# A decoder step for one Trainium2 core: the products of the cached keys run on GpSimd beside the memory attention and no longer beside the prompt attention

## The chip, the cores and the metric

The kernel runs on one core of one Trainium2 chip, as one launch. The metric is the time of one execution in device microseconds (us). Before the change three executions gave a median of 3589.09 us, between 3586.22 and 3598.66 us.

## What is computed

One inference step of a layer with three groups of heads. From one RMSNorm and one input projection come the queries, keys and values of a forgetting attention (6 heads of 64), the input of a state-space group, the queries of a memory attention (4 heads of 64), and gates. It is done for a prompt of 4096 tokens and for 8 new tokens (samples), each with 1024 earlier keys in a paged cache. Cut to what matters here:

```
# prompt: 4096 tokens
q, k, v, log_f, ga, u, gs, qm, gm = in_projection(xp, g_norm[l], w_in[l], b_f[l])
fox_o = fox_prompt(q, k, v, log_f)                    # causal attention with forget gates, 6 heads
ssm_y, h_last = s5_scan(u, h0, *ssm_params)
mk, mv = memory_kv(mem_prompt, g_mem[l], w_mem_kv[l])
mem_o = memory_attend(qm, mk, mv)                     # 4 heads over 256 memory tokens
xp = out_projection(xp, fox_o, ga, ssm_y, gs, w_glu[l], b_glu[l], mem_o, gm, w_out[l])
# samples: 8 new tokens, each with 1024 cached keys in 8 pages of 128
k_past = cache_k[l, page_table].reshape(dec_b, past_len, N_FOX_HEADS, HEAD_DIM)
fox_o = fox_sample(q, k, v, log_f, k_past, v_past, lf_past)
```

The work that is moved is the product of each sample's query with its cached keys: for 8 samples, 8 pages, 128 keys and 6 heads, the sum over 64 numbers of `q * k_past`.

## The kernel before

The program is a row of stages. Each stage is one block in which every engine has its own instruction stream, and at a block's end all five engines meet: each drains, and none begins the next block before the last has come. The stages are: input projection, forget gates, prompt attention (`fox_prompt`), memory attention (`memory_prompt`), state space (`ssm`), the samples' attention (`sample_attend`) and the output projection (`mix_out`). Nothing crosses a block's end but what lies in SBUF or DRAM, so a stage lasts as long as its slowest engine, and the program's time is the sum of the stages.

Each engine's order within a stage is written out by hand, with semaphores between engines.

**`fox_prompt`** loops over 6 heads; a head has 8 blocks of 512 queries, and 36 steps of four score tiles. TensorE makes a first pass of cheaper scores whose maxima VectorE takes (L1074), then the scores (L1336, L1337); ScalarE takes the exponential (L1206); TensorE multiplies by the values (L1288). VectorE also adds the exponentials in pairs in SBUF (L1108, L1109), splits the queries in two parts (L1055, L1057, L1058), writes the keys (L1064) and normalizes (L1087, L1089, L1096). After each block of 512 queries SyncE issues the store of the result (`mix_t<-og`, L949, two issues per block), which makes a mark in time: 8 per head. GpSimd (POOL here) takes no part in this loop. In this stage it first builds the constants of the state space (`ssm_c.tables`, its operations have the helper's lines L285 and L294), and then runs `Past.work`.

**`Past.work`** (L1669 to L1715) is all on POOL. It loads the page table and the first sample's query, broadcast over the partitions, then goes over 8 samples and, in each, over 4 chunks of 2 pages, with two chunk buffers. In each chunk it multiplies a 128x768 tile by the query (L1688) and halves the sums six times (L1701, widths 384 to 12; the last writes `past_qk`), waiting for itself between any two; then it reads two page numbers and issues the loads of the chunk after the next (L1679, 192 KB each). In the last chunk of a sample it also issues the load of the next sample's query (L1696). So there are 32 chunks, 32 products, 192 halving additions, 64 page loads, 8 query loads and one load of the page table. The buffers are `gp` and `st_big`, which the state-space constants no longer need then. The result, `past_qk`, is first read in `sample_attend`.

**`memory_prompt`** normalizes 256 memory tokens, projects them to keys and values, and then goes over 8 blocks of 512 queries in 4 tiles of 128, so 32 tiles. A tile is a chain: scores on TensorE (L1597), the maxima on VectorE (L1502), four exponentials with their totals on ScalarE (L1561), the reciprocal (L1510) and four multiplications `mem_pn<-mem_p,mem_rtot` on VectorE (L1514), transposes on TensorE (L1613), and their copy to SBUF on VectorE (L1522). Every fourth tile is followed by the product with the values (L1624) and the gating (L1538). On POOL this stage has one small operation (L1471), the root of the norm.

The lines that the change touches follow.

Of the kernel before, what the change touches and what calls it, by code (L numbers as in the profile page):

```python
# [35 lines left out]
P = 128  # L36
# [3 lines left out]
NF, WF = 6, 384  # L40
# [757 lines left out]
            pe.transpose(c.bank[2][0:NF * NT - P, 0:P], negc[:, P:NF * NT], c.ident[:]).then_inc(pe_step, 1)  # L798


def fox_prompt(nc, c, k_out, v_out, ssm_c, a, past):

# [61 lines left out]
    with ExitStack() as s:  # L866
        def sb(name, shape, dt=F32):
            return s.enter_context(nc.sbuf_tensor(name, shape, dt))
# [15 lines left out]
        p = sb("p", [P, PS, 512])  # L884
# [127 lines left out]
        @block.gpsimd  # L1012
        def _(pool):
            pool.memset(kone[HD:HD + 2, :].bitcast(F32), 1.0).then_inc(ones_set, 1)
            pool.wait_ge(ones_set, 1)
            pool.memset(qlo[HD:HD + 2, :, :].bitcast(F32), 0.0).then_inc(ones_set, 1)
            pool.wait_ge(ones_set, 2)
            pool.memset(qone[HD:HD + 2, :, :].bitcast(F32), 1.0).then_inc(ones_set, 1)
            pool.wait_ge(ones_set, 3)

            pool.memset(qone[HD:HD + 1, :, :].bitcast(F32), 0.0).then_inc(ones_set, 1)
            pool.wait_ge(ones_set, 4)

            pool.memset(zero[:], 0.0).then_inc(w_set, 1)
            pool.memset(sel[:], 0.0).then_inc(w_set, 1)
            pool.wait_ge(w_set, 2)
            for g in range(4):
                pool.memset(sel[32 * g:32 * g + 1, :], 1.0).then_inc(w_set, 1)
                pool.wait_ge(w_set, 3 + g)
            for r in range(2):  # L1030
                pool.tensor_copy(halves[HD * r:HD * (r + 1), :], c.ident[HD * r:HD * (r + 1), HD * r:HD * (r + 1)]).then_inc(w_set, 1)
                pool.wait_ge(w_set, 7 + r)
            ssm_c.tables(pool, c)
            k_buf = ssm_c.gp[:, 0:2, 0:past.CP * WF].rearrange("p j (n w) -> p j n w", n=past.CP)
            past.work(nc, pool, a, c, k_buf, ssm_c.big[:].rearrange("p g w -> p (g w)")[:, 0:WF])

        @block.vector
        def _(dve):
# [358 lines left out]
            fold(NF, -1)  # L1397


def memory_prompt(nc, c, mem, g_mem, w_kv, mk_out, mv_out):  # L1400


    NB = T // 512
# [2 lines left out]
    with ExitStack() as s:  # L1406
        def sb(name, shape, dt=F32):
            return s.enter_context(nc.sbuf_tensor(name, shape, dt))

        def sem(name):  # L1410
            return s.enter_context(nc.semaphore(name))

        x = sb("mem_x", [P, MT, D])
        w = sb("mem_w", [P, KD, 2 * WM])
# [9 lines left out]
        p = sb("mem_p", [P, 2, NM, NMEM])  # L1424
        pn = sb("mem_pn", [P, 2, NM, NMEM])
        pt = sb("mem_pt", [P, 2, NM, MT, 512])
        og = sb("mem_og", [P, 2, NHP, 512])
        loaded, step, powed, pe1 = sem("mem_loaded"), sem("mem_step"), sem("mem_powed"), sem("mem_pe")
        q_in = [sem("mem_q_in0"), sem("mem_q_in1")]
        s_done, max_done, exp_done, norm_done, tr_done, pt_done = (  # L1430
# [11 lines left out]
        @block.sync  # L1442
        def _(sp):
            with nc.allow_non_contiguous_dma(reason="1024 gains"):
                sp.dma_start(gm[:], g_mem.rearrange("o (k p) -> p (o k)", p=P)).then_inc(loaded, 16)
            sp.dma_start(x[:], mem.rearrange("o (t p) d -> p (o t) d", p=P)).then_inc(loaded, 16)
            sp.dma_start(w[:], w_kv.rearrange("o (k p) n -> p (o k) n", p=P)).then_inc(loaded, 16)

            def load(i, j):
                sp.dma_start(q[:, j], q_v[2 * i + j]).then_inc(q_in[j], 16)  # L1450
                sp.dma_start(gate[:, j], g_v[2 * i + j]).then_inc(q_in[j], 16)

            def store(i, j):

                sp.wait_ge(og_done, at(2 * NHP, i, NHP * (j + 1)))
                sp.sem_inc(turn, 1)
                sp.dma_start(m_v[2 * i + j], og[:, j]).then_inc(o_stored[j], 16)

            load(0, 0)
            load(0, 1)  # L1460
            with sp.Fori(0, NB // 2 - 1) as i:
                for j in range(2):
                    store(i, j)
                    load(i + 1, j)
            for j in range(2):
                store(NB // 2 - 1, j)

        @block.gpsimd
        def _(pool):
            pool.wait_ge(step, MT + 1)  # L1470
            pool.tensor_tensor(rstd[:], rin[:], c.minus_half[:, 0:MT], ALU.pow).then_inc(powed, 1)  # L1471

        @block.vector
        def _(dve):
# [983 lines left out]
def build(nc, a, o):  # L2458

    c = Core()  # L2460

    def scratch(name, shape):
        return nc.dram_tensor(name, shape, F32).ap()

    c.q_t = scratch("q_t", (WF, T))
    c.qm_t = scratch("qm_t", (WM, T))
    c.gate_t = scratch("gate_t", (D, T))
    c.mix_t = scratch("mix_t", (D, T))
    c.u_ft = scratch("u_ft", (WS, STEP, NCH))
    c.y_ft = scratch("y_ft", (WS, STEP, NCH))  # L2470
    c.negc_rows = scratch("negc_rows", (NF, T))
    c.ssm_gp = scratch("ssm_consts", (G, P, GPW))
    c.zs = scratch("z_sample", (8, DIN))
    c.ys_t = scratch("ys_t", (WS, 8))
    with ExitStack() as s:
        def sb(name, shape, dt=F32):
            return s.enter_context(nc.sbuf_tensor(name, shape, dt))

        c.ident, c.identb = sb("ident", [P, P]), sb("identb", [P, P], BF16)
        c.upper, c.lower_strict = sb("upper", [P, P]), sb("lower_strict", [P, P])  # L2480
        c.mask_kq, c.mask_qk = sb("mask_kq", [P, P], BF16), sb("mask_qk", [P, P], BF16)
        c.ones = sb("ones", [P, P])
        c.minus_half = sb("minus_half", [P, 8])
        c.flogit = sb("flogit", [P, T // P + 1, NF])
        c.negc = sb("negc", [P, NF, T // P])
        c.lfs = sb("lf_sample", [8, NF])
        c.mix_s = sb("mix_s", [P, KD, 8])
        c.bank = [s.enter_context(nc.psum_tensor(f"bank{i}", [P, 512], F32)) for i in range(8)]
        setup_constants(nc, c)
        past = Past(nc, s, a)  # L2490
        with nc.cleanup_on_exit(), ExitStack() as s2:
            ssm_c = SsmConstants(nc, s2)
            project_prompt(nc, c, a["x_prompt"], a["w_in"], a["g_norm"], o["k_prompt"], o["v_prompt"], ssm_c, a, o)
            forget_gates(nc, c, a["b_f"], o["logf_prompt"], o["logf_sample"])
            fox_prompt(nc, c, o["k_prompt"], o["v_prompt"], ssm_c, a, past)
        memory_prompt(nc, c, a["mem_prompt"], a["g_mem"], a["w_mem_kv"], o["memk_prompt"], o["memv_prompt"])
        with nc.cleanup_on_exit(), ExitStack() as s2:
            past.place_values(nc, s2)
            ssm(nc, c, a, o["ssm_prompt"], o["ssm_sample"], past)
            sample_attend(nc, c, a, past)  # L2500
        mix_out(nc, c, a, o["y_prompt"], o["y_sample"])
# [28 lines left out]
```

## Time and profile before

| | us |
|---|---|
| median of 3 executions | 3589.09 |
| lowest, highest | 3586.22, 3598.66 |
| the profiled execution, its own time | 3596.01 |
| its span, from first to last instruction | 3594.4 |
| prompt attention, POOL's `Past.work` in it | 1682.45 to 1976.73 of the span |
| end of the prompt attention's block | 2578.5 |
| memory attention's block | 2579.55 to 2801.0 |

All times below are us from the start of that span. PE is TensorE's matrix engine, PEld its weight loads, DVE is VectorE, ACT is ScalarE, POOL is GpSimd, SP is SyncE; a letter q behind an engine's name means its sequencer. A bank is a PSUM tile. A view that lists instructions in order of time merges neighbours of one kind, so that "x5" is five of them, whose common stretch is given.

### The profile page before, as it was taken

The numbers are of one execution on the slowest core, as the hardware profiler recorded it, in microseconds if no ns is written. First come the engines' busy times: TensorE is split into PE (matmuls) and PEld (weight loads), VectorE is DVE, ScalarE is ACT, GpSimd is POOL, SyncE is SP. The second block draws the span as 40 slices with busy tenths as digits, with TensorE's granted clock in tenths as the row PEclk, the third lists the DMA queues.
The fourth block names the chain that finished last, engine by engine and source line by source line (L and its number), as shares of the span: only waits on it lengthen the run. The fifth ranks groups of instructions, "written<-read, shape, count | busy, mean of one in ns | idle before, by whom it ended". The sixth has DMA issues, their size and how long they took to land. (4 is left out here: it accounts for less than half of the span.)

```text
span 3594.4 us, 46097 instructions
## 1 busy us (share of the span) xinstructions
PE 3225.9 (90%) x14828; PEld 2109.9 (59%) x14828; DVE 2030.9 (57%) x3161; ACT 966.8 (27%) x1840; POOL 682.1 (19%) x1267
## 2 busy tenths in 40 slices
PE   7999999999994998989998999999677896489998
PEld 6888888888872444444444444444244553267776
DVE  5334434443314887878888868777267465433342
ACT  1111111111111344343343444444233111022120
POOL 0000000000005777777667000000000000000000
PEclk9999999999995999999999999999887797699999
DMA  5535544553324112113223020010111675234432
GB/s 179 162 123 168 171 142 142 177 161 123 130 62 73 55 52 77 54 54 89 70 70 81 19 46 21 23 27 5 62 59 59 172 225 166 93 128 152 140 103 77
DMA packets 321160, 358.70 MB, mean 100 GB/s; under 512 B 152428, under 2 KB 253524, under 8 KB 320924
## 3 DMA queue, kind: packets, MB, share of 16 engines
q1 hardware_dynamic: 239060, 243.63, 22.9%
q10 hardware_dynamic: 72880, 74.89, 6.4%
q0 software_dynamic: 8992, 37.31, 3.1%
q8 instruction: 123, 2.02, 0.2%
q14 instruction: 105, 0.86, 0.1%
HBM read 256.04 MB, written 99.61 MB: 99 GB/s over the span
## 5 line engine op out<-in xcount | busy, mean ns | idle before, releaser
L1206 ACT ACTIVATE p<-bank,ncol 128x512 f32<-128x512 f32 (+1 forms) x864 | 543.3, 653 | 800.5 <-PE bank L1337 498.1
L1074 DVE TENSOR_REDUCE pm<-bank 128x1 f32<-128x512 f32 (+2 forms) x864 | 526.1, 640 | 190.4 <-PE bank L1268 141.8
L1288 PE MATMUL bank<-p,v_tok 128*64 128x512 f32 (+2 forms) x1728 | 428.1, 602 | 0.0
L1336 PE MATMUL bank<-qhi,kst 128*128 128x512 f32 (+1 forms) x864 | 385.1, 446 | 41.1 <-ACT p L1206 35.0
L616 PE MATMUL bank<-xhi,whi 128*128 128x512 f32 x1024 | 409.7, 400 | 2.8 <-DVE xlo L552 1.8
L616 PE MATMUL bank<-xhi,wlo 128*128 128x512 f32 x1024 | 404.5, 395 | 0.0
L616 PE MATMUL bank<-xlo,whi 128*128 128x512 f32 x1024 | 403.4, 394 | 0.0
L1268 PE MATMUL bank<-kone,qone 66*128 66x512 f32 (+2 forms) x864 | 345.6, 420 | 54.3 <-DVE pm L1074 26.9
L1337 PE MATMUL bank<-qlo,kone 66*128 66x512 f32 (+1 forms) x864 | 334.1, 387 | 0.0
L1109 DVE TENSOR_TENSOR p_pairs<-p 128x512 f32<-128x512 f32 (+2 forms) x432 | 301.6, 730 | 53.5 <-PE bank L1308 49.0
L1336 PEld LDWEIGHTS bank<-qhi,kst 128*128 128x128 f32 x864 | 165.6, 192 | 267.8 <-issue 145.6
L514 DVE CAST whi<-wraw 128x3072 fp32r<-128x3072 f32 (+2 forms) x64 | 104.3, 1629 | 376.3 <-PE bank L616 280.6
L1268 PEld LDWEIGHTS bank<-kone,qone 66*128 66x128 f32 x864 | 170.5, 200 | 121.0 <-DVE pm L1074 64.5
L1288 PEld LDWEIGHTS bank<-p,v_tok 128*64 128x64 f32 x1728 | 122.0, 143 | 180.5 <-issue 130.8
L616 PEld LDWEIGHTS bank<-xhi,whi 128*128 128x128 f32 x1024 | 192.8, 188 | 45.6 <-issue 2.8
L616 PEld LDWEIGHTS bank<-xhi,wlo 128*128 128x128 f32 x1024 | 192.8, 188 | 45.2
L616 PEld LDWEIGHTS bank<-xlo,whi 128*128 128x128 f32 x1024 | 193.4, 189 | 42.7
L2432 PE MATMUL bank<-wo_hi,mx_hi 128*128 128x512 f32 x512 | 205.8, 402 | 0.8 <-DVE wo_raw L2352 0.8
L2432 PE MATMUL bank<-wo_hi,mx_lo 128*128 128x512 f32 x512 | 203.0, 397 | 0.0
L2432 PE MATMUL bank<-wo_lo,mx_hi 128*128 128x512 f32 x512 | 203.0, 396 | 0.0
L516 DVE TENSOR_TENSOR wlo<-wraw,whi 128x3072 fp32r<-128x3072 f32 (+2 forms) x64 | 198.3, 3099 | 2.2
L683 ACT ACTIVATE fstage<-bank 128x512 f32<-128x512 f32 x104 | 62.3, 599 | 456.6 <-PE bank L616 456.5
(398 smaller groups left out, 4762.3 us busy)
## 6 DMA issues: line engine op xcount, KB each, us to landing
wraw<-in_w_in SPq DMA_DIRECT2D x40, 1536.0 KB, 6.7
ssm_consts<-gp POOLq DMA_DIRECT2D x6, 3080.0 KB, 10.8
x_tok<-in_x_prompt SPq DMA_DIRECT2D x32, 512.0 KB, 5.4
wraw<-in_w_in SPq DMA_DIRECT2D x16, 1024.0 KB, 5.8
gate_t<-fstage ACTq DMA_DIRECT2D x64, 256.0 KB, 2.2
mx_x<-in_x_prompt SPq DMA_DIRECT2D x32, 512.0 KB, 3.2
out_y_prompt<-mx_xo ACTq DMA_DIRECT2D x32, 512.0 KB, 2.7
wraw<-in_w_in SPq DMA_DIRECT2D x8, 1560.0 KB, 8.5
```

Of the source, the lines that this page charges most:

```text
L514: dve.tensor_copy(hi, raw).then_inc(whi_done, 1)
L516: dve.tensor_tensor(wlo[:, slot, :, 0:w], raw, hi.bitcast(F32), ALU.subtract).then_inc(wlo_done, 1)
L616: mm = pe.matmul(dst, lhsT, rhs, start=(k == 0 and ws is whi and xs is xhi), stop=(k == KD - 1 and ws is wlo))
L683: act.activation(out, bank[:], ACT.Silu if scale is None else ACT.Copy, scale=1.0 if scale is None else scale).then_inc(evac_done, 1)
L1074: dve.tensor_reduce(pm[:, b % 2, r, ch:ch + 1], c.bank[XB + n % NPRE][:, 0:w], AX.X, ALU.max).then_inc(pre_max, 1)
L1109: dve.tensor_tensor(out[:, q1:512], p[:, n % PS, q1:512], p[:, (n + 1) % PS, q1:512], ALU.add).then_inc(paired, 1)
L1206: act.activation(p[:, n % PS, q0:512], c.bank[n % SB][:, q0:512], ACT.Exp, bias=ncol[:, KG * r + i:KG * r + i + 1]).then_inc(ex, 1)
L1268: mm = pe.matmul(bank[:, 0:w], qone[:, b % QS, q], kone[:, 512 * ch:512 * ch + w], start=True, stop=True)
L1288: pe.matmul(c.bank[OB][rows, q0:512], v[:, KG * r + i, :], p[:, (n0 + i) % PS, q0:512], start=(r == 0 and q0 == 0), stop=(r == b and i >= ...
L1336: pe.matmul(bank[:, q0:512], kst[:, j * P:(j + 1) * P], qhi[:, b % QS, q0:512], start=True, stop=False)
L1337: mm = pe.matmul(bank[:, q0:512], kone[:, j * P:(j + 1) * P], qlo[:, b % QS, q0:512], start=False, stop=True)
L2432: mm = pe.matmul(c.bank[4 + 2 * (t % 2) + h][:], ms_[:, j, k, t * P:(t + 1) * P], ws_[:, k, 512 * h:512 * (h + 1)], start=(k == 0 and ws_ ...
```

## The change

`Past.work` is called in `memory_prompt`, on POOL, after the one small operation that POOL has there, and no longer in `fox_prompt`. Since the buffers `gp` and `st_big` are gone by then, the memory stage gets two tiles of its own, `past_k` (6 KB per partition) and `past_q` (1.5 KB). The code of `Past.work` is as it was. The other lines only pass the arguments.

```
-def fox_prompt(nc, c, k_out, v_out, ssm_c, a, past):
+def fox_prompt(nc, c, k_out, v_out, ssm_c, a):
...
             ssm_c.tables(pool, c)
-            k_buf = ssm_c.gp[:, 0:2, 0:past.CP * WF].rearrange("p j (n w) -> p j n w", n=past.CP)
-            past.work(nc, pool, a, c, k_buf, ssm_c.big[:].rearrange("p g w -> p (g w)")[:, 0:WF])
...
-def memory_prompt(nc, c, mem, g_mem, w_kv, mk_out, mv_out):
+def memory_prompt(nc, c, mem, g_mem, w_kv, mk_out, mv_out, a, past):
...
+        past_k, past_q = sb("past_k", [P, 2, past.CP, WF]), sb("past_q", [P, WF])
...
             pool.wait_ge(step, MT + 1)
             pool.tensor_tensor(rstd[:], rin[:], c.minus_half[:, 0:MT], ALU.pow).then_inc(powed, 1)
+            past.work(nc, pool, a, c, past_k[:], past_q[:])
```

What `Past.work` does in a chunk (unchanged; `PER` is 7, `SUMS` is 6, `CP` is 2, `NCK` is 4):

```
pool.wait_ge(self.k_in[ch % 2], 16 * CP * (NCK // 2 * b + ch // 2 + 1))
pool.tensor_tensor(k, k, q_buf.unsqueeze(1).to_broadcast([P, CP, WF]), ALU.mult).then_inc(self.summed, 1)
w = HD
kv = k.rearrange("p n (h d) -> p n h d", d=HD)
for m in range(self.SUMS):
    w //= 2
    pool.wait_ge(self.summed, n0 + m + 1)
...
    pool.tensor_tensor(out, kv[:, :, :, 0:w], kv[:, :, :, w:2 * w], ALU.add).then_inc(self.summed, 1)
if ch + 2 < NCK or not last:
    pool.wait_ge(self.summed, n0 + PER)
    pool.sem_inc(self.turn, 1)
    load(b + (ch + 2) // NCK, (ch + 2) % NCK)
```

On POOL, at the start of the moved work, this is what stands in a row in the two programs. L374 and L375 end the state-space constants, L2491 lies between the two stages, and `mem_rstd` is the memory stage's one operation; the lines of the changed program are one or two numbers off those of the program before.

```order
 L375 DMA ssm_consts<-gp 128x4x1540
+L866 UNCONDITIONAL_BRANCH
+L2491 ISA x2
+L1467 UNCONDITIONAL_BRANCH
+L1470 TENSOR_TENSOR mem_rstd<-mem_rin,minus_half 128x2
 L1707 DMA pages<-in_page_table 1x16x4
-L1708 DMA st_big<-z_sample 128x384
```

The page table's load, and all that follows it, now stands behind the end of the prompt attention's block and behind `mem_rstd`.

The end of the moved work on POOL, in the program before:

```order
1093 L1701 TENSOR_TENSOR past_qk<-gp 128x12
1094 L866 UNCONDITIONAL_BRANCH
1095 L2491 ISA x2
1096 L1468 UNCONDITIONAL_BRANCH
1097 L1471 TENSOR_TENSOR mem_rstd<-mem_rin,minus_half 128x2
1098 L1406 UNCONDITIONAL_BRANCH
1099 L1795 UNCONDITIONAL_BRANCH
1100 L1797 MEMSET ssm_us 8x512
```

And in the changed program, at the same place:

```order
1093 L1701 TENSOR_TENSOR past_k<-past_k 128x12x16
1094 L1701 TENSOR_TENSOR past_k<-past_k 128x12x8
1095 L1701 TENSOR_TENSOR past_k<-past_k 128x12x4
1096 L1701 TENSOR_TENSOR past_k<-past_k 128x12x2
1097 L1701 TENSOR_TENSOR past_qk<-past_k 128x12
1098 L1404 UNCONDITIONAL_BRANCH
1099 L1795 UNCONDITIONAL_BRANCH
1100 L1797 MEMSET ssm_us 8x512
```

The last product's sum was followed by the rest of the prompt attention; now it is the last that POOL does before the end of the memory attention's block, and the state space's first instruction (`ssm_us`) stands behind it. The instructions of all other engines are the same, in the same order.

## Rows read from the trace of the kernel before

**Rows 1.** The page: busy us and share of the span of each engine.

```profile
PE 3225.9 (90%) x14828; PEld 2109.9 (59%) x14828; DVE 2030.9 (57%) x3161; ACT 966.8 (27%) x1840; POOL 682.1 (19%) x1267
```

**Rows 2.** End of the memory attention's block by engine: sequencer instruction, duration ns, start us.

```profile
L1406 POOLq DRAIN  x1: 844/844/844, 2594.7 to 2594.7; - x1
...
L1406 DVEq DRAIN  x1: 730/730/730, 2797.0 to 2797.0; - x1
...
L1406 ACTq COMPARE_BRANCH  x1: 38/38/38, 2800.6 to 2800.6; - x1
...
L1406 SPq EVENT_SEMAPHORE  x1: 17/17/17, 2801.0 to 2801.0; - x1
```

**Rows 3.** POOL in order of time: `Past.work` begins (start us, length us).

```profile
1682.45 0.56 POOL L1707 DMA_DIRECT2D pages<-in_page_table  x1 [11.30 <-DMA ssm_consts<-gp]
...
1690.28 1.83 POOL L1688 TENSOR_TENSOR gp<-gp,st_big 128x768 f32<-128x768 f32 x1 [0.16 <-DMA gp<-in_cache_k]
```

**Rows 4.** POOL in order of time: two late chunks, the last addition, and `mem_rstd`.

```profile
1939.36 1.83 POOL L1688 TENSOR_TENSOR gp<-gp,st_big 128x768 f32<-128x768 f32 x1
...
1948.99 1.85 POOL L1688 TENSOR_TENSOR gp<-gp,st_big 128x768 f32<-128x768 f32 x1
...
1957.21 1.86 POOL L1688 TENSOR_TENSOR gp<-gp,st_big 128x768 f32<-128x768 f32 x1
...
1976.52 0.21 POOL L1701 TENSOR_TENSOR past_qk<-gp 128x12 f32<-128x12 f32 x1 [0.18 <-POOL gp L1701]
2594.72 0.74 POOL L1471 TENSOR_TENSOR mem_rstd<-mem_rin,minus_half 128x2 f32<-128x2 f32 x1 [617.99 <-DVE mem_rin L1483]
```

**Rows 5.** Where POOL ends the prompt attention's block (sequencer, ns, start us).

```profile
L866 POOLq DRAIN  x1: 6516/6516/6516, 1976.9 to 1976.9; - x1
```

**Rows 6.** The first and the last mark used: stores of finished query blocks, SP.

```profile
1675.96 3.04 SPq L949 DMA_DIRECT2D mix_t<-og  x2
...
2375.95 1.16 SPq L949 DMA_DIRECT2D mix_t<-og  x2
```

**Rows 7.** Stretches between marks: length, busy us of each engine, PE clock, DMA share.

```profile
1676.00:1929.35 253.35, 229.12 (x1045) 109.71 (x1045) 205.48 (x314) 100.87 (x168) 168.39 (x245) 0.95 0.29 81
1929.35:1982.72 53.37, 49.70 (x231) 24.88 (x231) 45.41 (x77) 19.72 (x33) 34.62 (x53) 0.94 0.23 62
2155.04:2203.60 48.56, 46.39 (x230) 23.43 (x230) 41.87 (x77) 19.73 (x33) 0.00 (x0) 1.00 0.09 22
2155.04:2375.95 220.91, 214.59 (x1047) 106.64 (x1046) 169.54 (x315) 101.91 (x168) 0.00 (x0) 0.99 0.10 25
```

**Rows 8.** DVE by line and shape, 1690 to 1977: busy us, mean ns.

```profile
L1074 DVE TENSOR_REDUCE pm<-bank 128x1 f32<-128x512 f32 x142 | 92.4, 682 | 30.0 <-PE bank L1268 28.0 <-PE bank L1271 0.9
L1109 DVE TENSOR_TENSOR p_pairs<-p 128x512 f32<-128x512 f32 x62 | 57.9, 975 | 4.1 <-PE bank L1308 4.0
...
L1108 DVE COPY p_pairs<-p 128x128 f32<-128x128 f32 x18 | 13.8, 765 | 0.0
```

**Rows 9.** The same, 1990 to 2277.

```profile
L1074 DVE TENSOR_REDUCE pm<-bank 128x1 f32<-128x512 f32 x168 | 110.6, 685 | 33.5 <-PE bank L1268 30.2 <-PE bank L1271 0.9
L1109 DVE TENSOR_TENSOR p_pairs<-p 128x512 f32<-128x512 f32 x74 | 47.4, 683 | 6.6 <-PE bank L1308 6.5
...
L1108 DVE COPY p_pairs<-p 128x128 f32<-128x128 f32 x20 | 4.3, 216 | 0.0
```

**Rows 10.** The memory stage's DVE normalization, all 128 (line view, 2603 to 2801).

```profile
L1514 DVE TENSOR_SCALAR mem_pn<-mem_p,mem_rtot 128x256 f32<-128x256 f32 x128 | 36.5, 349 | 1.4
```

**Rows 11.** POOL's page loads, all 64: ns min, median, max.

```profile
L1679 POOL DMA_DIRECT2D gp<-in_cache_k x64: 548/560/653, 1685.8 to 1965.1; - x64
...
  issue: 65.2, 64
```

**Rows 12.** Most of the memory stage; the state space's first 20 us; columns as in rows 7.

```profile
2619.00:2791.00 172.00, 122.73 (x626) 72.89 (x628) 130.14 (x303) 65.37 (x256) 0.00 (x0) 0.77 0.18 61
...
2800.00:2820.00 20.00, 10.82 (x43) 9.31 (x44) 2.46 (x14) 0.78 (x2) 0.51 (x1) 0.50 0.84 197
```

More of the change, by code:

```diff
@@ L2494, in build @@
             forget_gates(nc, c, a["b_f"], o["logf_prompt"], o["logf_sample"])
-            fox_prompt(nc, c, o["k_prompt"], o["v_prompt"], ssm_c, a, past)
-        memory_prompt(nc, c, a["mem_prompt"], a["g_mem"], a["w_mem_kv"], o["memk_prompt"], o["memv_prompt"])
+            fox_prompt(nc, c, o["k_prompt"], o["v_prompt"], ssm_c, a)
+        memory_prompt(nc, c, a["mem_prompt"], a["g_mem"], a["w_mem_kv"], o["memk_prompt"], o["memv_prompt"], a, past)
         with nc.cleanup_on_exit(), ExitStack() as s2:
```

## The prediction, made before the changed kernel ran

> **What bounds the kernel now.** I read the page first [rows 1]: PE is busy in 90% of the span and POOL in 19%, so the change moves work of an engine with much room. That is not the question, though. The stages are walled off from each other by the block ends, so what counts is which engine comes last in each of the two stages, and what POOL does to its neighbours while it runs.
>
> So I looked second at the memory attention's block end [rows 2]. POOL begins to drain at 2594.7, since its one operation is done; DVE, which works in a chain with PE and ACT, at 2797.0; ACT, which waits for the last stores, at 2800.6; the next block is entered at 2801.0. POOL is idle for 206 us of this 221 us stage.
>
> Third, how long POOL's moved work takes: in order of time it begins at 1682.45, its first product stands at 1690.28 [rows 3], and the last addition ends at 1976.52 + 0.21 = 1976.73 [rows 4]. That is 7.83 us of loads ahead and 286.45 us for the 32 chunks, 294.3 us in all. It does not fit into the 206 us that are free. In the prompt attention it does: that block ends 600 us after POOL is done.
>
> Fourth, what POOL costs the prompt attention while it runs there. The stores of finished query blocks are marks at the same place in each head [rows 6]. From the first mark of one head to the first of the next is 253.35 us with POOL at work, and 220.91 us with POOL idle; the next piece of a head, two query blocks and some, is 53.37 against 48.56 us [rows 7]. PE's granted clock is 0.95 and 0.94 with POOL and 0.99 and 1.00 without, and PE is busy in 229 of 253 us in place of 215 of 221: PE waits more, it has no more to do. Who keeps it waiting stands in the lines of DVE [rows 8, 9]. Maxima taken from PSUM last the same with POOL and without (682 and 685 ns). The pair additions, with two inputs from SBUF, last 975 against 683 ns, and the copies from SBUF to SBUF 765 against 216. So POOL's work delays just those DVE instructions that work from SBUF, and DVE passes the delay on to ACT and PE.
>
> **The change, part by part.**
>
> *Prompt attention, gain.* The marks at 1676.0 and 1982.72 enclose POOL's 294.3 us. That stretch is 253.35 + 53.37 = 306.72 us; the same stretch of a head without POOL is 220.91 + 48.56 = 269.47 us [rows 7]. The gain is 37.2 us. POOL has nothing else in this stage after 1682, so this part is clean. The state-space constants, POOL's work ahead of it, stay, with what they cost.
>
> The Trainium skill (SBUF — State Buffer, Who interferes with whom) says that DVE and GpSimd share a pair of SBUF ports as an exclusive lock, which a DVE copy or `tensor_scalar` in a two-port mode and a DVE operation with two SBUF inputs ask for, and a reduction does not. By that rule, the three kinds of rows agree.
>
> By DVE's rows alone the gain would be the sum of its waits, 62 x 0.292 + 18 x 0.549 = 28 us for the two largest groups; the marks measure the whole directly, and I use 37.2.
>
> *Memory stage, cost.* POOL can begin when `mem_rstd` is done, 2594.72 + 0.74 = 2595.46 [rows 4]. The loads ahead of the first product take 7.83 us as before [rows 3], so the first product is at 2603.3. Then 32 chunks. Between how much?
> - Upper end: as measured beside the prompt attention, 286.4 us.
> - Lower end: with no delay from DVE. The quickest chunks are those at 1939.36 to 1948.99, 9.63 us with the load of a query, and 1948.99 to 1957.21, 8.22 us without [rows 4]. 7 x 9.63 + 23 x 8.22 + the last two, which load nothing, at about 5.5 = 267 us; I take 269, because 8.22 is from the last sample, which is written out, and not from the loop.
> - Which: in the memory stage the DVE instructions that could delay POOL are the 128 `mem_pn` multiplications from SBUF to SBUF, 36.5 us [rows 10], or 13% of some 280 us. Beside the prompt attention the pair additions and the copies alone are 47.4 + 4.3 us when undisturbed, 18% of 287 us [rows 9]. So some 0.7 of the 17.4 us between the ends, or a little less, since smaller DVE groups from SBUF come on top there: 280 us.
>
> The last addition then ends at 2603.3 + 280 = 2883.3. At the end of the prompt attention's block POOL's drain after this same work lasted 6.5 us, from 1976.9 [rows 5], where it was 0.84 us behind `mem_rstd` [rows 2]. I can't see what it waits for; there it was hidden under 600 us of other work. The same instructions stand before it now, so I take it whole: 6.5, with 0.2 before it and 0.4 for the meeting of the engines (ACT's 2800.6 to 2801.0). State space begins at 2890.4 in place of 2801.0: 89.4 us later, counted in the old times.
>
> *DVE's chain in the memory stage.* The `mem_pn` multiplications stand on the chain of every tile, and will now be delayed as the copies were: 128 x 0.549 = 70 us at most by that row. The chain would end at 2797.7 + 70 = 2868, with 3.3 for the store 2871. That is under POOL's 2883 and costs nothing. Its cover is 12 to 19 us.
>
> *Downstream.* PE will be idle some 90 us longer at the wall. Its clock in the first 20 us of the state space is at half already, 1.2 GHz [rows 12], so there is nothing more to lose. The page loads (64 of 192 KB) leave a stretch with a DMA share of 0.29 [rows 7] and join one with 0.18 [rows 12], and each is issued a chunk, some 8 us, before its use. `past_qk` is read a stage later. All zero.
>
> *Sum.* -37.2 + 89.4 = +52.2 us. The profiled execution (3596.0 by its own time, span 3594.4) was 6.9 us over the median; I put the difference on the median: 3589.1 + 52.2 = 3641 us.
>
> **The rivals.**
>
> *DVE's chain and POOL hold each other up, and the stage is longer than either sum.* For it: four `mem_pn` stand back to back, and each may find a POOL instruction under way and hold the next one up. If each of the 128 holds POOL for its full 0.349 us, the chunks take 269 + 45 = 314 us in place of 280, and the total is 3641 + 34 = 3675. Against it: beside the prompt attention at least 51.7 us of such DVE work cost POOL 17 us, not 52. Half of it, 3645 to 3662, is likelier.
>
> *Loads starve.* POOL issues its loads itself, and DVE may keep it from doing so. If each of the 64 waits for one run of four `mem_pn`, four times 0.285 us, it is 64 x 1.14 = 73 us more, 3714. Against it: all 64 issues lasted between 548 and 653 ns among many SBUF to SBUF copies of DVE [rows 8, 11]. The Trainium skill (SBUF — State Buffer, two separate sides) warns of this: a DMA issued by GpSimd can't write its descriptors while DVE is in a two-port mode, about 620 ns alone and 3100 overlapped. The row does not bear it out for this program.
>
> *The prompt attention does not give the time back,* because PE, ACT and the first pass take its place as the bound. Then it is 3589 + 89 = 3678; half of it, 3660. Against it: heads without POOL ran at 220.91 us in this same execution.
>
> *No slower than before.* The moved work runs quicker here. POOL's chunk has 2.0 us of idle before its two load issues (65.2 us in 64 gaps [rows 11]), part of it waits for its own additions. If these gaps closed and DVE delayed nothing, the chunks would take 269 - 65 = 204 us, POOL would end at 2807 + 7, and the total would be 3589 + 13 - 37 = 3565. It decides from 7.1 us per chunk: 2603.3 + 32 x 7.1 + 7.1 is 37 us over 2801. Against it: the quickest chunk is 8.22, and the gaps there are as long as elsewhere, so they are POOL's own issue time and not DVE's doing.
>
> **How the numbers follow.** The forecast, POOL last in the memory stage and nearly its own pace, 0.70. Its own range: chunks 269 to 286, drain 0.1 to 6.5 us: 3623 to 3648. Holding each other up, 0.15 (3645 to 3675). Prompt attention gives back half or less, 0.06. Starved loads, 0.03. Not slower, 0.04, of which 0.01 falls within 0.3%. The remaining 0.02 is a cost I haven't seen. The range for 8 in 10: 3618 to 3663, which takes the first case with the scatter of the measurement (some 5 us), and half of the second and third. 0.3%, 11 us, is what a measurement of this kernel can tell from no change. Slower 0.95, same 0.02, faster 0.03.
>
> **What would show it.** Heads in the prompt attention from 1682 on at 221 us each, `p_pairs` additions at 683 ns, the block's end 37 us earlier. In the memory stage: POOL's first product 24 us after the block begins, chunk starts 8.2 to 9 us apart, `mem_pn` at 0.7 to 0.9 us in place of 0.35, DVE's last instruction 10 to 30 us before POOL's last, a POOL drain of 6.5 us, and the state space beginning about 311 us after the memory stage in place of 221. It would be wrong if `mem_pn` slowed the chunks beyond 9 us, if DVE were last at the wall, or if the state space lost time at its start.

## The result, and the profile after

The changed kernel takes 3636.99 us (median of 4, 3635.22 to 3642.14) against 3588.0 us for the kernel before (median of 4 beside it, 3586.22 to 3598.66). The ratio is 1.0133 with a 95% interval of 1.011 to 1.0155: slower by 49 us. The forecast was 3641 us, in a range of 3618 to 3663.

The end of the memory attention's block in the changed kernel, by engine (sequencer instruction, duration in ns, start in us), which answers to [rows 2] and [rows 5]:

```profile
L1404 DVEq DRAIN  x1: 730/730/730, 2795.1 to 2795.1; - x1
...
L1404 ACTq COMPARE_BRANCH  x1: 38/38/38, 2798.7 to 2798.7; - x1
...
L1404 POOLq COMPARE_BRANCH  x1: 43/43/43, 2836.5 to 2836.5; - x1
L1404 POOLq DRAIN  x1: 6024/6024/6024, 2836.7 to 2836.7; - x1
L1404 SPq EVENT_SEMAPHORE  x1: 17/17/17, 2842.9 to 2842.9; - x1
```

DVE begins to drain (to wait until its own work is finished, at the block's end) at 2795.1 and ACT is through at 2798.7; then all engines but POOL stand still for 44 us. POOL's last addition ends at 2836.5, its drain takes 6.0 us more, and the state space begins at 2842.9. The prompt attention's block had ended at 2542.0, 36.5 us earlier than before.

The heads of the prompt attention, read between marks as in [rows 7] (length, busy us of each engine, PE clock, DMA share, GB/s). The first row is the head that took 253.35 us with POOL at work:

```profile
1670.76:1892.49 221.73, 215.01 (x1044) 107.09 (x1044) 168.47 (x313) 101.12 (x167) 0.00 (x0) 0.99 0.15 40
...
2119.00:2339.40 220.40, 214.82 (x1048) 106.69 (x1046) 169.72 (x315) 101.61 (x168) 0.00 (x0) 0.99 0.10 25
```

DVE's groups there, 1690 to 1977, answering to [rows 8]: pair additions at 685 ns and copies at 217, where it was 975 and 765.

```profile
L1107 DVE TENSOR_TENSOR p_pairs<-p 128x512 f32<-128x512 f32 x71 | 45.7, 685 | 6.6 <-PE bank L1306 6.5
...
L1106 DVE COPY p_pairs<-p 128x128 f32<-128x128 f32 x22 | 4.8, 217 | 0.0
```

And the memory stage by line and shape (busy us, mean ns, idle before), DVE's normalization from 2566 to 2800, which answers to [rows 10], and POOL's own groups from 2558 to 2840:

```profile
L1514 DVE TENSOR_SCALAR mem_pn<-mem_p,mem_rtot 128x256 f32<-128x256 f32 x128 | 77.3, 665 | 1.4
L1522 DVE COPY mem_pt<-bank 128x512 f32<-128x512 f32 x64 | 41.6, 679 | 2.5 <-PE bank L1613 2.5
```

```profile
L1688 POOL TENSOR_TENSOR past_k<-past_k,past_q 128x768 f32<-128x768 f32 x32 | 58.2, 1820 | 0.5
L1679 POOL DMA_DIRECT2D past_k<-in_cache_k x64 | 35.7, 557 | 66.4 <-issue 66.4
L1701 POOL TENSOR_TENSOR past_k<-past_k 128x384 f32<-128x384 f32 x32 | 31.6, 988 | 2.2
```

`mem_pn` went from 349 to 665 ns. The copy `mem_pt`, which reads PSUM, stayed at 679 (682 before). POOL's instructions have the lengths of the quickest ones before: DVE does not hold POOL up here.

PE in most of the tile loop; the same columns for the kernel before are the first line of [rows 12]:

```profile
2583.00:2790.00 207.00, 138.54 (x610) 75.20 (x612) 169.26 (x301) 64.93 (x256) 137.81 (x221) 0.70 0.32 100
```

For nearly the same number of matmuls (610 here, 626 before) PE is busy 138.5 us in place of 122.7, at a granted clock of 0.70 in place of 0.77. So PE's own instructions take longer too, and not DVE's alone; how much of that lies on the tiles' chain is not shown.

Stage by stage, in us, from one release of the engines to the next (the rows of the block ends, read for each kernel; these are single profiled executions):

| kernel | prompt attention | head with POOL | memory | state space | median | ratio to before |
|---|---|---|---|---|---|---|
| before | 1482.8 | 253.4 | 221.5 | 225.7 | 3588.0 | |
| changed | 1446.4 | 221.7 | 299.9 | 226.1 | 3637.0 | 1.0133 |
| no products | 1456.9 | 222.5 | 219.3 | 228.3 | 3572.4 | 0.9924 |
| half in memory | 1473.0 | 247.9 | 234.9 | 229.3 | 3599.4 | 1.0013 |
| six in state space | 1467.5 | 235.5 | 219.3 | 245.5 | 3594.6 | 0.9986 |
| filler before the drain | 1448.4 | 224.8 | 307.5 | 231.0 | 3651.8 | 1.0157 |
| no page loads | 1474.5 | 251.7 | 217.8 | 223.6 | 3585.8 | 0.9999 |
| loads, tiny products | 1452.9 | 226.6 | 220.2 | 229.2 | 3559.0 | 0.9922 |
| seven in memory | 1459.2 | 230.7 | 263.2 | 226.1 | 3611.9 | 1.0054 |
| ACT normalizes | 1480.2 | 249.5 | 214.4 | 226.5 | 3589.6 | 1.001 |
| half in memory, ACT normalizes | 1466.5 | 246.8 | 216.5 | 226.4 | 3580.8 | 0.9957 |
| 5 memory, 3 state space, ACT | 1453.9 | 224.4 | 216.8 | 240.6 | 3572.6 | 0.993 |
| 5 memory, 3 state space, DVE | 1459.7 | 228.7 | 246.6 | 236.3 | 3603.9 | 1.0026 |
| changed, ACT normalizes | 1457.8 | 225.5 | 298.6 | 227.7 | 3646.5 | 1.014 |

"Head with POOL" is the head whose first mark lies at 1670 to 1680, in which the moved work began in the kernel before. The medians of the rows belong to different runs of the kernel before (its medians there were 3588 to 3598), so ratios are to be compared and not medians. The prompt attention as a whole scatters: the head just before this one, where POOL builds the state-space constants and all kernels are alike, took 245.7 to 256.6 us. So its cost is read from the one head. That head scatters too: it took 249.5 to 253.4 us in the three kernels with all products beside it (before, no page loads, ACT normalizes), and 221.7 to 228.7 in the six with none (changed, no products, filler, both 5 and 3 splits, changed with ACT). The means are 27 us apart. The memory stage without POOL's work and with `mem_pn` on DVE took 217.8 to 221.5 us in five kernels, the state space without it 223.6 to 231.0.

### The profile page after: what moved, and what is told of

It reads as the page before. It is cut to its first block and busy times, and to the rows that moved or that the text cites. A ratio compares the mean times of both kernels' runs of the same rounds, so it can differ in the third digit from the quotient of the medians.

```text
span 3635.3 us, 46098 instructions
## 1 busy us (share of the span) xinstructions
PE 3228.5 (89%) x14828; PEld 2113.0 (58%) x14828; DVE 2026.9 (56%) x3161; ACT 966.8 (27%) x1840; POOL 661.4 (18%) x1267
## 5 line engine op out<-in xcount | busy, mean ns | idle before, releaser
L1286 PE MATMUL bank<-p,v_tok 128*64 128x512 f32 (+2 forms) x1728 | 419.4, 590 | 0.0
L1107 DVE TENSOR_TENSOR p_pairs<-p 128x512 f32<-128x512 f32 (+2 forms) x432 | 282.1, 685 | 54.7 <-PE bank L1306 50.1
```

The lines of the kernel that those rows point to most:

```text
L1107: dve.tensor_tensor(out[:, q1:512], p[:, n % PS, q1:512], p[:, (n + 1) % PS, q1:512], ALU.add).then_inc(paired, 1)
L1286: pe.matmul(c.bank[OB][rows, q0:512], v[:, KG * r + i, :], p[:, (n0 + i) % PS, q0:512], start=(r == 0 and q0 == 0), stop=(r == b and i >= ...
```

## The experiments

### The floor: no products at all

`Past.work` is replaced by the load of the page table and zeros in `past_qk`.

```
-            past.work(nc, pool, a, c, k_buf, ...)
+            pool.dma_start(past.pages[:], a["page_table"]...).then_inc(past.p_in, 16)
+            pool.memset(past.qk[:], 0.0).then_inc(past.summed, 1)
```

> The kernel before without the products of the cached keys: no page of keys is loaded, no product is made, and past_qk is filled with zeros by POOL, so this part of the result is left out. It gives the floor under both kernels. Theory (POOL's instructions delay DVE in the prompt attention): that block ends 36 to 38 us earlier than in the kernel before, the memory stage takes its old 222.5 us, and the median is 3588 - 37 = 3551 us. Rival (the heads got quicker in the changed kernel for another reason, as the tiles that no longer lie in one stage): the block ends less than 20 us earlier, 3568 or more.

The head took 222.5 us, the memory stage 219.3. So without the products the prompt attention runs as in the changed kernel, and the tiles that no longer lie in one stage have no part in it. The ratio of 0.9924 (0.9899 to 0.995) is 27 us, between 18 and 36: less than the 37 expected, though this head was 31 us shorter than the one of before. In the changed kernel the whole block was 36.5 us shorter, in this one 25.9; 5 us of the former lie ahead of the mark at 1676, where the two kernels don't differ. With the 27 us between the heads' means of the table, the saving is nearer to 27 us than to 37. (The old 222.5 us of the expectation are the table's 221.5 with the 1.0 us between the two blocks.)

### Half of the samples in each stage

```
-    def work(self, nc, pool, a, c, k_buf, q_buf):
+    def work(self, nc, pool, a, c, k_buf, q_buf, b0, b1):
...
+            past.work(nc, pool, a, c, k_buf, ..., 0, 4)             # fox_prompt
...
+            past.work(nc, pool, a, c, past_k[:], past_q[:], 4, 8)   # memory_prompt
```

> Samples 0 to 3 beside the prompt attention, 4 to 7 beside the memory attention, so that POOL ends long before the memory stage does (16 chunks, 135 us and 8 of loads). Theory (both stages pay for POOL by DVE's delays, and POOL's being last comes on top in the changed kernel): prompt attention 18 us shorter than in the kernel before; memory stage 20 to 25 us longer, since 134.6 us of the chunks overlap the tiles and the whole overlap cost 35 us; median 3588 to 3597. Rival (only POOL's being last at the wall costs in the memory stage, the delays of mem_pn are absorbed): memory stage within 5 us of 222.5, median 3568 to 3575.

POOL is done well before the wall, and still the memory stage is 13.4 us longer (234.9): `mem_pn` is at 503 ns over the stage. Hidden work was not free, as the theory said, though it cost less than the 20 to 25 us expected. The prompt attention missed the other way: 18 us shorter was expected, the block was 9.8 shorter and the head only 5.5 (247.9). Four samples in that head cost nearly as much as all eight, of which the head holds some 84% of the time; the kernel with ACT and the same half shows it again (246.8). The ratio of 1.0013 (0.9995 to 1.0031) is no gain. `mem_pn` over the stage and the block's end:

```profile
L1516 DVE TENSOR_SCALAR mem_pn<-mem_p,mem_rtot 128x256 f32<-128x256 f32 x128 | 56.4, 503 | 1.4
```

```profile
L1406 POOLq DRAIN  x1: 3002/3002/3002, 2723.1 to 2723.1; - x1
...
L1406 DVEq DRAIN  x1: 730/730/730, 2801.8 to 2801.8; - x1
```

POOL begins its drain 79 us ahead of DVE's.

### Six samples beside the state space

> Samples 0 and 1 beside the prompt attention, 2 to 7 beside the state space, where PE is busy 198 of 236 us and DVE 130. POOL needs about 8 + 24 chunks of 8.65 = 216 us there and is not last. Theory (a delay of DVE costs only where DVE stands on the chain; here PE is nearly the bound, and DVE has room): prompt attention 28 us shorter, state space 0 to 8 us longer, median 3560 to 3570. Rival (DVE's three operations with two SBUF inputs per group, 72 of them, are on the chain and are each delayed by 0.3 us, so the time is only moved): state space 20 us longer or more, median 3580 or more.

The edit is the same division, with 0, 2 in `fox_prompt` and 2, 8 in `ssm`. Measured 0.9986 (0.9969 to 1.0003). The head in the prompt attention fell to 235.5, but the state space rose from 225.7 to 245.5, so the rival held (it asked for 20 us or more): DVE's delays were on the chain there too. The lines in this kernel and then in the kernel before:

```profile
L1847 DVE TENSOR_TENSOR ssm_cg<-ssm_turns,ssm_vs 128x512 f32<-128x512 f32 x24 | 32.1, 1337 | 0.8
...
L1836 DVE TENSOR_TENSOR ssm_vc<-bank,ssm_turns 128x512 f32<-128x512 f32 x24 | 16.5, 687 | 18.6 <-issue 15.8 <-PE bank L1939 2.8
```

```profile
L1844 DVE TENSOR_TENSOR ssm_cg<-ssm_turns,ssm_vs 128x512 f32<-128x512 f32 x24 | 16.6, 693 | 0.8
...
L1833 DVE TENSOR_TENSOR ssm_vc<-bank,ssm_turns 128x512 f32<-128x512 f32 x24 | 16.6, 691 | 39.2 <-issue 34.4 <-PE bank L1936 4.8
```

With both inputs from SBUF this operation nearly doubled, from 693 to 1337 ns, and the other two of the group rose from 685 and 692 to 957 and 911; with one input from PSUM it stayed (691 and 687). I had read PE's 198 busy us of 236 as room for DVE; the chain of a group runs through DVE whatever its share.

### What the drain is

Sixteen memsets of POOL behind the last product, each waiting for the one before.

```
+            for i in range(16):
+                pool.memset(past_q[:], 0.0).then_inc(past.summed, 1)
+                pool.wait_ge(past.summed, 225 + i)
```

> The changed kernel with 16 small memsets of 0.5 us on POOL behind the last product, each waiting for the one before, some 9 us in all. It asks what POOL's drain of 6.0 us at the memory stage's end is. If it is a fixed price of the drain, the drain stays at 6 us and the median grows by 9 to 3646. If it is the end of something that runs beside POOL's instructions (the loads that it issued), the drain shrinks to 0.6 us and the median grows by 3 to 4 us, to 3641.

```profile
L1404 POOLq DRAIN  x1: 6024/6024/6024, 2845.7 to 2845.7; - x1
```

The drain is 6.024 us, as without the filler, and the memory stage is 7.6 us longer (307.5). So it is a price of the drain itself and not the end of something under way while POOL works.

### Products without loads, loads without products

Both in the kernel before. The first leaves out 60 of 64 page loads, with the reads of their page numbers and the wait in each chunk, so that POOL multiplies what is in its buffers. The second cuts each product and addition to one column per page or head, two to twelve numbers per partition, so most of each product is left out.

```
-                    load(b + (ch + 2) // NCK, (ch + 2) % NCK)                    # first
...
-                pool.tensor_tensor(k, k, q_buf.unsqueeze(1).to_broadcast([P, CP, WF]), ALU.mult)   # second
+                pool.tensor_tensor(k[:, :, 0:1], k[:, :, 0:1], ..., ALU.mult)
```

> The kernel before (all products beside the prompt attention), but only the first two chunks of keys are loaded; the other 60 page loads are left out, so POOL multiplies what is in its buffers and the sample's result is not that of the reference. The 224 products and additions stay. Theory (the products' reads and writes of SBUF delay DVE): about 30 us of delay stay, the heads with POOL are as long per product as before, median within 6 us of the kernel before. Rival (issuing and landing the page loads is what disturbs the prompt attention): most of the delay goes, median 20 us or more under the kernel before. POOL's drain behind the work: 0.6 to 1.4 us if it goes with the number of loads issued (6 us for 72, 3 us for 36), 6 us if it goes with the products.

> The kernel before with all 64 page loads, and each product and addition cut to one column per page or head (about 0.2 us each in place of 0.2 to 1.8), so most of the products is left out. Theory: the delay of the prompt attention goes with the time in which POOL holds SBUF, which falls from 4.5 to about 1.5 us per chunk: a third of 30 us is left, median 15 to 25 us under the kernel before. Rival (loads disturb): as in the kernel before, within 6 us. Drain: 6 us if it goes with the loads.

Without loads the head stayed at 251.7 us, the ratio is 0.9999 (0.9981 to 1.0017), and DVE's pair additions lasted 1179 ns, more than the 975 of [rows 8]. With the loads and tiny products the head took 226.6, the ratio is 0.9922 (0.9895 to 0.995), and the additions were undisturbed (the same group in the one kernel, 1690 to 1890, and in the other, 1690 to 1870):

```profile
L1109 DVE TENSOR_TENSOR p_pairs<-p 128x512 f32<-128x512 f32 x47 | 53.5, 1179 | 4.2 <-PE bank L1308 4.1
```

```profile
L1109 DVE TENSOR_TENSOR p_pairs<-p 128x512 f32<-128x512 f32 x49 | 31.5, 685 | 6.6 <-PE bank L1308 6.5
```

So the loads do no measurable harm, and the delay comes from the long products and additions. I had expected a third of it to stay with seven short operations per chunk. None can be told from scatter: 226.6 us lies among the heads without products (221.7 to 228.7), and the ratio is that of the kernel without products. The drains, by the same view, in the first and the second:

```profile
L866 POOLq DRAIN  x1: 1612/1612/1612, 1891.6 to 1891.6; - x1
```

```profile
L866 POOLq DRAIN  x1: 6516/6516/6516, 1873.9 to 1873.9; - x1
```

The drain goes with the loads that POOL issued in the block: 79 of them in the kernel before (6 of constants, the page table, 8 queries, 64 pages) at 6.516 us, 73 in the changed kernel at 6.024, 36 in half of it at 3.002, and 19 without page loads at 1.612. That is 82 to 85 ns for each. With 6 or 7 DMAs in the block it was 0.56 to 0.63 us. It isn't the drain's only price: POOL's drain at the program's end took 1.4 us with 9, and the one behind `mem_rstd` 0.84 with none.

### Seven samples in the memory stage

> One sample beside the prompt attention, seven beside the memory attention. Theory (POOL is last at the wall at 33.7 us per sample plus 0.75 of drain): memory stage 299.9 - 34.5 = 265.4 us, DVE's chain done some 15 us earlier than POOL; prompt attention 3 to 6 us longer than in the changed kernel; median 3610 to 3625. Rival (DVE's chain is nearly the bound, and the two hold each other up): memory stage above 275 us.

The prompt attention was 12.8 us longer than in the changed kernel where 3 to 6 were expected (9 in the head, 230.7). The memory stage took 263.2 us, 36.7 less than with eight (34.5 expected, to 265.4), and the ratio was 1.0054 (1.0035 to 1.0072). Here DVE began its last drain at 2807.5 and POOL its own at 2813.8: the two nearly meet (6 us where 15 were expected), and still the stage ends by POOL's count.

### Who is delayed: mem_pn on ACT

```
             def normalize(i, j, t):
                 dve.reciprocal(rtot[:, t % 2, :], tot[:, t % 2, :]).then_inc(r_done, 1)
-                for h in range(NM):
-                    dve.tensor_scalar(pn[:, t % 2, h, :], p[:, t % 2, h, :], rtot[:, t % 2, h:h + 1], None, ALU.mult)
...
+                        for h in range(NM):                       # on ACT, behind the tile's exponentials
+                            act.activation(pn[:, t % 2, h, :], p[:, t % 2, h, :], ACT.Copy, scale=rtot[:, t % 2, h:h + 1])
```

> The kernel before, but in the memory stage the 128 multiplications mem_pn are made by ACT (a copy with a scale per row) and no longer by DVE, whose other operations there read PSUM. No POOL work in this stage. It is the control of the next run, in which half of the products stand beside it. Both theories: ACT's time per tile grows from 2.7 to 4.6 us of busy time and is on the chain; memory stage 221.5 us plus 0 to 30.

> Samples 0 to 3 beside the prompt attention and 4 to 7 beside the memory attention, as in the second run, and the 128 multiplications mem_pn on ACT, as in the eighth. DVE then works in the tiles from PSUM alone. Theory (what POOL costs a hidden stage is the delay of DVE instructions that work from SBUF to SBUF): the memory stage takes what the control took, 214.4 us, within 3 us, where the same half of the products cost it 13 to 15 us with mem_pn on DVE. Rival (POOL's work slows the tiles in another way, by loads or by PE's clock): 225 us or more.

The control took 214.4 us in the memory stage, 7 less than with DVE, where 0 to 30 more was expected. I read this as ACT adding less to a tile's chain than DVE's freed time gives back, which no run shows by itself. In the tile loop PE's granted clock was 0.87 in place of 0.76, but PE was busy 124.5 us in place of 126.7, so the clock gave back some 2 us at most by its own instructions. In the whole kernel the 7 us don't show: the ratio is 1.001 (0.9988 to 1.0031). With half of the products beside it, it took 216.5, that is 2.1 more, where the same half had cost 13.4 with DVE. The ratio of the second is 0.9957 (0.994 to 0.9975). Its lines: ACT's normalization stays at 497 ns with POOL at work, and DVE's copies from PSUM at 691 (690 in the control). PE's granted clock in the tile loop was 0.85, near the control's.

```profile
L1564 ACT ACTIVATE mem_pn<-mem_p,mem_rtot 128x256 f32<-128x256 f32 x128 | 54.6, 497 | 20.4 <-DVE mem_rtot L1511 20.4
...
L1518 DVE COPY mem_pt<-bank 128x512 f32<-128x512 f32 x64 | 44.2, 691 | 22.9 <-PE bank L1615 20.5
```

> The changed kernel (all eight samples beside the memory attention), with mem_pn on ACT as in the control. Theory (POOL alone ends the memory stage, at its undisturbed pace, and the tiles' chain has no say): the stage stays at 299.9 us, within 1.5 us, although the chain is done 30 to 40 us earlier, 85 us ahead of the wall; median as that of the changed kernel, ratio 1.011 to 1.015. Rival (DVE's mem_pn and POOL hold each other up, so POOL gains where DVE leaves): stage shorter by 5 us or more.

The stage took 298.6 us against 299.9, with DVE's last drain at 2769.4 and POOL's at 2847.1, 78 us apart:

```profile
L1404 DVEq DRAIN  x1: 730/730/730, 2769.4 to 2769.4; - x1
...
L1404 POOLq DRAIN  x1: 6024/6024/6024, 2847.1 to 2847.1; - x1
```

POOL's 32 chunks took 268.8 us against 269.8 beside `mem_pn` on DVE. The ratio is 1.014 (1.0111 to 1.0168). So the chain of the tiles has no say in the changed kernel's time, and `mem_pn` cost POOL 1 us at most.

### A version that beats both

No products beside the prompt attention, five samples beside the memory attention, three beside the state space; once with `mem_pn` on ACT, once on DVE.

> No products beside the prompt attention, samples 0 to 4 beside the memory attention with mem_pn on ACT, 5 to 7 beside the state space. Theory: prompt attention as in the changed kernel (about 30 us shorter than before); POOL done in the memory stage at 18.4 + 7.8 + 168.6 + 4 = 199 us, under 214.4, so that stage stays at 214 to 217; state space 9 us longer (six samples cost 18). Sum 28 to 30 us under the kernel before, ratio 0.992, faster than both kernels. Rival (a cost per product that no stage hides): within 10 us of the kernel before.

> The same split, with mem_pn on DVE as it was. Theory: prompt attention 30 us shorter, memory stage 16 to 18 us longer by the delay of mem_pn (four samples cost 13 to 15), state space 9 us longer; 3 to 6 us under the kernel before, so within 0.3%. Rival (mem_pn is not where POOL's cost in the memory stage lies): memory stage within 4 us of 220 and 20 us or more under the kernel before.

With ACT the ratio is 0.993 (0.9905 to 0.9955), 25 us under the kernel before, 28 to 30 expected, and some 2% under the changed one. It is as fast as the kernel without products (0.9924). The memory stage is at 216.8, the head at 224.4; the state space cost 14.5 us, more than the 9 expected, and 10.6 in the kernel with DVE for the same three samples; the difference is within the stage's scatter of 7 us. With DVE it is 1.0026 (1.0008 to 1.0045), where 3 to 6 us under the kernel before was expected: the memory stage took 246.6, 25 us more than before in place of 16 to 18. Four samples had cost 13.4 there, and with seven and with eight the tiles' chain was 34 us longer. The cost per sample is not even, and I can't say why; that it goes away with `mem_pn` on ACT holds in both pairs.

## Why the prediction was right

- *Prompt attention.* 37.2 us forecast, 36.5 by the block. That the size fits is luck, since its parts don't. The head with POOL gave 31.6 us (253.35 to 221.73), 5 us came ahead of the moved work, which is scatter, and the later head that POOL had also touched took 225.7 us before and 226.6 after. Its first piece did fall as forecast, from 53.4 to 48.6 us, but the rest of the head took longer; whether the gain there is lost or is hidden by scatter is open. Over all kernels the heads say 27 us, the blocks 25, and the floor run 27 (18 to 36). So the term was some 10 us too large, and the profiled pair hid it.
- *POOL's own time.* Start by 7.9 us of loads, as forecast. The 32 chunks were put at 280 us and took 269.8 (2566.72 to 2836.5): the lower end of the step. The reason given for 280, that `mem_pn` would delay POOL, failed (268.8 without it). The quickest chunks of before were simply the undisturbed ones.
- *The drain.* 6.5 forecast, 6.0 measured; that it would come back in full was right, and the runs say what sets it.
- *DVE's chain.* Bounded at 70 us, it was 35 longer (2795.1 + 0.7 less the block's start, against the same before), 40 by `mem_pn`'s 128 x 0.316. It cost nothing here, as forecast, because POOL was last by 41 us. The step was cautious by half: a single copy waited 549 ns on average, the four `mem_pn` of a tile 244, 305, 290 and 424 in their order. Part of the 35 us can be PE's, whose clock fell from 0.77 to 0.70; the forecast had no term for it, and how the 35 divide is not shown.
- *Sum.* 89.4 - 37.2 = 52.2 forecast for the state space's start and the end; in the profiled executions it is 42 us at the state space's start (2842.9 against 2801.0) and 41 at the end (span 3635.3 against 3594.4), in the medians 49. The profiled execution of before took 8 us more than its median, that of the changed kernel its median. Of the 11 us by which the forecast exceeds the two spans, 10 are the chunks. In the medians the forecast is off by 3 us only, and that is two errors of about 10 us that cancel: the memory stage grew by 80 us against the mean of the five without POOL's work (89.4 forecast), and the prompt attention gave 27 (37.2 forecast). The mechanism held: POOL was last in the memory stage, nearly at its own pace.
- *Rivals.* That DVE and POOL hold each other up is refuted by the changed kernel with ACT. Starved loads: the issues took 557 ns on average beside `mem_pn`. That the prompt attention would give nothing back is refuted by the heads. That the moved work would be quick enough to cost nothing is refuted too: POOL's idle time before its load issues stayed (66.4 us, 65.2 before). The Trainium skill (SBUF — State Buffer, Who interferes with whom) describes the lock as taken by whoever comes first, the other fully blocked. Of DVE the rows say so. Of POOL they don't in this stage: its 128x768 product has a mean of 1820 ns, and 1811 was the shortest before. Beside the prompt attention they do of both: the 128x384 addition lasted 1118 ns there and 988 in the memory stage, and the 32 chunks 286 us in place of 270.

## What to carry to other kernels

Work on an idle GpSimd has two prices, and neither stands in its busy share: it must end before the stage's other engines do, and while it runs with long operands it delays VectorE instructions that work from SBUF to SBUF or with two SBUF inputs, which costs time where VectorE lies on a chain (here it did in three stages). Before such work is moved, compare its length, drain and all, with the idle time of the stage that is to hide it; here 294 us went into 206. And free the chain first: with one group of VectorE instructions moved to ScalarE, half of the work became nearly free (2 us in place of 13) in a stage that it had slowed.

## What the runs showed of the hardware

- GpSimd's drain at a block's end grows with the DMAs that it issued in the block, 82 to 86 ns each between 16 and 79 of them (1.376 us at 16, 6.516 at 79). In the run without page loads 12 of the 19 were issued over 200 us before the drain.
- The delay between VectorE and GpSimd was lopsided in the memory stage: with GpSimd's tensor operations at work, VectorE's 128x256 `tensor_scalar` went from 349 to 665 ns on average, while GpSimd's 32 chunks took 269.8 us, and 268.8 with that work on ScalarE. Beside the prompt attention, where VectorE also adds two SBUF inputs, they took 286.4.
- Seven GpSimd operations of two to twelve numbers per partition in each chunk, in place of long ones, left VectorE's pair additions at 685 ns, as if GpSimd were idle.
- In the memory attention's tile loop TensorE's granted clock (a mean over stretches at 2.4 and 1.2 GHz, 1.0 and 0.5) was 0.75 to 0.77 with `mem_pn` on VectorE, 0.70 to 0.72 with all of GpSimd's work beside it (0.74 with half), and 0.85 to 0.87 with `mem_pn` on ScalarE, with and without GpSimd's work.
